# Three steps of a chunked recurrence moved between the phases of its last tiles, and selection rounds moved out from between its last steps

## The edit

Steps 1, 2 and 3 of the walk need only the results of tiles 0 and 1 (chunks 1 to 3 with their `M`, `N` and `r`). They move from the end of the stage into the phases of tiles 2 and 3: step 1 behind `first_sum`, step 2 behind `inputs`, step 3 behind `across16`. They use PSUM banks that the tiles leave free at that place (`s_place`, `ys_place`), with waits for the copies that free them. Steps 4 to 7 stay at the end. The rounds of selection between the steps are taken out. One round more stands at the start of the stage (4 for 3), one more behind the phases of tiles 0 and 1 (6 for 5), and one fewer behind the first sums of tiles 2 and 3.

```diff
+    EARLY = 3
+    s_place = lambda q: {1: (3, 0), 2: (3, 1), 3: (0, 0)}.get(q, (2 + q % 2, 0))
+    ys_place = lambda q: {1: (7, 0), 2: (7, 1), 3: (4, 0)}.get(q, (6 + q % 2, 0))
+    step_tile = lambda place: m.ps[:, place[0], place[1] * C * HD:(place[1] + 1) * C * HD].rearrange("p (n f) -> p n f", f=HD)
...
             def across16(t):
                 j = t % 2
+                if t >= 2:
+                    pe.wait_ge(s["s_out"], 2)
+                    pe.wait_ge(s["ys_out"], 2)
...
                 pe.wait_ge(s["x0_out"], t + 1)
+                if t >= 2:
+                    pe.wait_ge(s["s_out"], EARLY)
+                    pe.wait_ge(s["ys_out"], EARLY)
                 product(bank(t, 2), w.ZB[j], w.X0[j]).then_inc(s["u0"], 1)
...
             def next_state(q):
+                if q == 1:
+                    pe.wait_ge(s["n_out"], 2)
+                    pe.wait_ge(s["r_added"], 2)
+                    pe.wait_ge(s["h2_out"], 3)
+                elif q == EARLY:
+                    pe.wait_ge(s["x0_out"], 3)
                 if q >= 2:
                     pe.wait_ge(s["s_out"], q - 1)
...
             def state_to_out(q):
                 t, c = q // 2, q % 2
-                if q >= 3:
+                if q == 1:
+                    pe.wait_ge(s["yv_out"], 2)
+                    pe.wait_ge(s["h2_out"], 4)
+                elif q == 2:
+                    pe.wait_ge(s["ys_out"], 1)
+                elif q == EARLY:
+                    pe.wait_ge(s["x0_out"], 4)
+                elif q >= EARLY + 3:
                     pe.wait_ge(s["ys_out"], q - 2)
-                elif q == 1:
+                elif q == EARLY + 1:
                     pe.wait_ge(s["yv_out"], STEPS)
...
                 for t in lanes:
                     first_sum(t)
+                if 2 in lanes:
+                    next_state(1)
+                    state_to_out(1)
                 for t in lanes:
                     eighths(t)
                 for t in lanes:
                     inputs(t)
+                if 2 in lanes:
+                    next_state(2)
+                    state_to_out(2)
                 for t in lanes:
                     sixteens(t)
                 for t in lanes:
                     across16(t)
+                if 2 in lanes:
+                    next_state(3)
+                    state_to_out(3)
...
-            for q in range(1, CHUNKS):
+            for q in range(EARLY + 1, CHUNKS):
                 if q + 1 < CHUNKS:
                     next_state(q)
...
+            def step(q):
+                now = slice(64 * q, 64 * q + 64)
+                if q == 1:
+                    dve.wait_ge(s["n_out"], 2)
+                    dve.wait_ge(s["yv_out"], 2)
+                if q + 1 < CHUNKS:
+                    dve.wait_ge(s["s_made"], q)
+                    nc.vector.tensor_tensor(state(q + 1), s_bank(q), of_chunk(w.N, q), ALU.add).then_inc(s["s_out"], 1)
+                dve.wait_ge(s["ys_made"], q)
+                nc.vector.tensor_tensor(w.v[:, :, now], w.v[:, :, now], ys_bank(q), ALU.add).then_inc(s["ys_out"], 1)
+
             for t in (0, 1):
                 decayed(t)
-            select.rounds(dve, 3)
+            select.rounds(dve, 4)
...
-                select.rounds(dve, 2)
+                    select.rounds(dve, 2)
+                else:
+                    step(1)
+                    select.rounds(dve, 1)
                 for t in lanes:
                     dve.wait_ge(s["z1_out"], t + 1)
                     added(w.ZA[t % 2], w.ZB[t % 2], t, "z2", "z2_out")
                 select.rounds(dve, 2)
+                if 2 in lanes:
+                    step(2)
                 for t in lanes:
                     dve.wait_ge(s["z2_out"], t + 1)
                     added(w.ZB[t % 2], w.ZA[t % 2], t, "z3", "z3_out")
                 select.rounds(dve, 2)
+                if 2 in lanes:
+                    step(3)
...
                 if 0 in lanes:
-                    select.rounds(dve, 5)
+                    select.rounds(dve, 6)
...
-            for q in range(1, CHUNKS):
-                t, now = q // 2, slice(64 * q, 64 * q + 64)
-                if q + 1 < CHUNKS:
-                    dve.wait_ge(s["s_made"], q)
-                    nc.vector.tensor_tensor(state(q + 1), s_bank(q), of_chunk(w.N, q), ALU.add).then_inc(s["s_out"], 1)
-                dve.wait_ge(s["ys_made"], q)
-                nc.vector.tensor_tensor(w.v[:, :, now], w.v[:, :, now], ys_bank(q), ALU.add).then_inc(s["ys_out"], 1)
-                select.rounds(dve, 1)
+            for q in range(EARLY + 1, CHUNKS):
+                step(q)
             select.rounds(dve, 3 * Select.ROUNDS)
```

More of the change, by code:

```diff
@@ L2585, in rwkv_recurrence_stage @@
     ident = lambda c: m.ident[half(c), half(c)]
-    s_bank = lambda q: m.ps[:, 2 + q % 2, 0:C * HD].rearrange("p (n v) -> p n v", v=HD)
-    ys_bank = lambda q: m.ps[:, 6 + q % 2, 0:C * HD].rearrange("p (n t) -> p n t", t=HD)
+    EARLY = 3
+    s_place = lambda q: {1: (3, 0), 2: (3, 1), 3: (0, 0)}.get(q, (2 + q % 2, 0))
+    ys_place = lambda q: {1: (7, 0), 2: (7, 1), 3: (4, 0)}.get(q, (6 + q % 2, 0))
+    step_tile = lambda place: m.ps[:, place[0], place[1] * C * HD:(place[1] + 1) * C * HD].rearrange("p (n f) -> p n f", f=HD)
+    s_bank = lambda q: step_tile(s_place(q))
+    ys_bank = lambda q: step_tile(ys_place(q))
     of_chunk = lambda M, q: three64(M[q // 2])[:, 3 * (q % 2):3 * (q % 2) + 3, :]
```

## What the kernel has to compute

```
def step(S, inp):
    r_t, w_t, k_t, v_t, a_t, b_t = inp
    sa = jnp.einsum('bhvk,bhk->bhv', S, a_t)
    S = S * w_t[:, :, None, :] + sa[..., None] * b_t[:, :, None, :] + v_t[..., None] * k_t[:, :, None, :]
    return S, jnp.einsum('bhvk,bhk->bhv', S, r_t)
```

## Baseline

| what | value |
|---|---|
| median of 3 runs | 3755.46 us |
| lowest and highest run | 3755.22 and 3755.9 us |
| span of the profiled execution, first to last instruction | 3752.9 us |
| PE busy | 3593.5 us, 96% of the span |
| DVE busy | 2070.7 us, 55% |
| ACT busy | 1419.9 us, 38% |
| POOL busy | 104.8 us, 3% |

### Profiler output for the unedited kernel

The page is one execution under the profiler, slowest core; times in us unless marked ns, Lnnn a source line. Parts: engine busy times, 40 slices in busy tenths (PEclk is TensorE's granted clock), DMA queues, the critical chain, the costliest instruction groups (busy, mean ns, idle before and its releaser), DMA issues. The chain is left out here.

```text
span 3752.9 us, 61356 instructions
## 1 busy us (share of the span) xinstructions
PE 3593.5 (96%) x26204; PEld 3104.7 (83%) x26204; DVE 2070.7 (55%) x3438; ACT 1419.9 (38%) x2273; POOL 104.8 (3%) x159
## 2 busy tenths in 40 slices
PE   8999999899999998999997899999999997899998
PEld 8999999788899997888776578888888875668886
DVE  7767653544476636443479564444443468664443
ACT  6844332544453324232333343223322343343222
POOL 0000000111000000000001100000000001100000
PEclk9999999999899999999998999999999998999999
DMA  3233232222223332333310023333333320013332
GB/s 134 79 96 91 91 89 83 73 69 74 80 63 96 88 94 78 100 93 98 105 45 3 23 79 102 99 94 98 98 97 94 108 62 2 24 62 98 99 95 74
DMA packets 86847, 303.19 MB, mean 81 GB/s; under 512 B 9632, under 2 KB 9760, under 8 KB 86320
## 3 DMA queue, kind: packets, MB, share of 16 engines
q1 hardware_dynamic: 86576, 299.28, 26.1%
HBM read 297.11 MB, written 2.13 MB: 80 GB/s over the span
## 5 line engine op out<-in xcount | busy, mean ns | idle before, releaser
L690 DVE TENSOR_TENSOR two_w_lo<-one_raw,two_w_hi 128x1024 fp32r<-128x1024 f32 (+1 forms) x334 | 400.5, 1199 | 773.8 <-ACT two_w_hi L682 770.7
L705 PE MATMUL psum<-two_x_hi,two_w_hi 128*128 128x512 f32 x1768 | 695.6, 393 | 1.2 <-DVE two_rows L1353 0.9
L705 PE MATMUL psum<-two_x_hi,two_w_lo 128*128 128x512 f32 x1768 | 688.5, 389 | 0.0
L705 PE MATMUL psum<-two_x_lo,two_w_hi 128*128 128x512 f32 x1768 | 687.9, 389 | 0.0
L682 ACT CAST two_w_hi<-one_raw 128x1024 fp32r<-128x1024 f32 (+1 forms) x334 | 342.2, 1026 | 835.1 <-PE psum L705 828.5
L705 PEld LDWEIGHTS psum<-two_x_hi,two_w_hi 128*128 128x128 f32 x1768 | 331.8, 188 | 84.7 <-issue 15.5
L2139 PE MATMUL psum<-one_x_hi,one_w_hi 128*128 128x264 f32 (+1 forms) x1376 | 391.8, 285 | 7.8 <-DVE one_x_lo L790 7.3
L705 PEld LDWEIGHTS psum<-two_x_lo,two_w_hi 128*128 128x128 f32 x1768 | 331.9, 188 | 70.7 <-issue 2.4
L2139 PE MATMUL psum<-one_x_lo,one_w_hi 128*128 128x264 f32 (+1 forms) x1376 | 390.0, 283 | 0.0
L705 PEld LDWEIGHTS psum<-two_x_hi,two_w_lo 128*128 128x128 f32 x1768 | 331.8, 188 | 69.9
L2139 PE MATMUL psum<-one_x_hi,one_w_lo 128*128 128x264 f32 (+1 forms) x1376 | 389.6, 283 | 0.0
(11 more groups left out here) (510 smaller groups left out, 6686.8 us busy)
## 6 DMA issues: line engine op xcount, KB each, us to landing
one_raw<-in_swi_in SPq DMA_DIRECT2D x172, 512.0 KB, 3.5
one_raw<-in_ffn_in SPq DMA_DIRECT2D x88, 512.0 KB, 3.8
one_raw<-in_swi_out SPq DMA_DIRECT2D x64, 448.0 KB, 3.3
one_raw<-in_mix_in SPq DMA_DIRECT2D x54, 512.0 KB, 3.6
one_raw<-in_attn_w SPq DMA_DIRECT2D x32, 512.0 KB, 3.9
one_raw<-in_swi_out SPq DMA_DIRECT2D x32, 512.0 KB, 3.5
one_raw<-in_ffn_out SPq DMA_DIRECT2D x32, 448.0 KB, 3.3
one_raw<-in_lru_w SPq DMA_DIRECT2D x24, 512.0 KB, 5.3
```

The source lines that it names most:

```text
L690: self.nc.vector.tensor_tensor(lo, self.m.raw[:, u % self.RAW, 0:self.cols(u)], hi.bitcast(FP32), ALU.subtract).then_inc(self.s["w_lo"], 1)
L705: last = self.nc.tensor.matmul(self.m.ps[:, bank, :], a[:, w], b[:, k0 + k, :], start=(start and k == 0 and q == 0), stop=(stop and k == n ...
```

## Timing with the edit

About level: a run takes 0.25% more time than it did.

The changed kernel takes 3763.56 us, median of 9 runs (3758.94 to 3771.12), the kernel before 3755.9 us beside it (9 runs, 3752.17 to 3759.38). The ratio is 1.0025, 95% interval 1.0017 to 1.0033, so the change costs 9.4 us (6.4 to 12.4); the two medians alone lie 7.7 us apart. The forecast was +6.4 us and 3761.8 us, range 3757.5 to 3767.0.

What follows compares the result with a forecast made beforehand. VectorE was taken to bound the recurrence at the stage's start and between pairs, PE the transitions. Terms 3.02 + 1.67 + 1.0 - 0.32 + 1.4 - 0.4 = +6.4 us gave 3761.8 us, range 3757.5 to 3767.0.

Steps and rivals of the forecast that it cites:

- One more round at the start: Start of the stage: the fourth round delays the first masked copy by its whole 1.51 us a pass, +3.02 us.
- The clock falls in the widened gap: Rival: PE's wait for the first masked copies grows, its clock halves behind it; 2.0 us a pass, 3763.8 or 3765.8; chance 0.25.
- last sign of being wrong: The prediction called itself wrong if a half clock stretches PE's first products of the stage; it decides from 1.2 us extra.
- One more round between the pairs: Between tiles 0, 1 and tiles 2, 3: a sixth round costs 1.25 us in the first pass, 0.42 in the second, +1.67.
- Three steps in the phases: Phases of tiles 2 and 3: steps 1 and 2 mostly hidden in PE's idle time, step 3 paid; +0.5 a pass, +1.0.
- The tail: End of the stage: four steps, then five rounds and the closing mask, 9.58 us for 9.74; -0.16 a pass, -0.32.
- Instruction supply: Last transitions: PE's stops, read as coming every 128 matmuls, fall on other matmuls; -0.4 us, bounds plus and minus 3.
- The hand-over: Start of the next stage: PE, idle some 5.8 us before it, runs longer at half clock; 0.7 a pass, +1.4 us.
- the early delay is not taken in: Rival denied here: PE is held by instruction supply, so the two extra rounds cost about half of 4.7 us; 3758.5; chance 0.18.
- steps 1 and 2 are not paid in full: Rival denied here: the moved steps do not fit PE's idle time, each pass pays 2.2 us, not 0.5; 3765.1; chance 0.08.
- the next stage starts behind the last round: Against the rival that the next stage starts while VectorE finishes the five last rounds: 5.2 us a pass back, 3751.5; chance 0.04.

Runs made afterwards that it cites:

- the second comparison: The changed kernel, unedited, measured again against the kernel before: ratio 1.0033 (1.0020 to 1.0045), +12.4 us.
- the early steps alone: The changed kernel with every selection round where the kernel before has it, three left behind the last step: 0.9999 of the kernel before, -0.4 us.
- every round hidden: The changed kernel with three rounds at the start, five between the pairs, the others moved to where VectorE waits for PE: 0.9964 of the kernel before, -13.5 us.

## Looking back

### Why the prediction held, and where it did not

The median falls 1.8 us above the predicted time and inside the range. But by the ratio the change costs 9.4 us where the forecast's sum was 6.4, over the 0.2% that the prediction named (its chances gave 0.59 to within, 0.39 to slower); the second comparison, with +12.4, says the same. So the time lies in the range, while one part of the mechanism was wrong. Step by step:

- **One more round at the start**, +3.02: measured 1.51 in each pass. Right.
- **The clock falls in the widened gap**: left out of the sum, held as a rival with 0.25. This is the step that failed, and by the prediction's own last sign of being wrong: a half clock stretched the products. The rival happened, in both passes of both profiles of the changed kernel. Its price was set at 2.0 us a pass and measures 1.55 (3.06 less 1.51); 6.4 + 3.1 gives +9.5, the measured total, though other terms moved as well (below), so that this close fit is in part luck. The argument against it was that pauses of 2.22 and 1.13 us left the clock whole. They do, but the new pause was 3.72, and no pause inside the stage that the rows showed was as long; the start of the stage, behind 9.72 us of pause, did run at half clock. Nor had shorter pauses always left the clock whole: in its first pass the same profile shows a granted clock of 0.54 and 0.56 over the sixteens and the products behind them, with pauses of 2.09 and 1.22 us in front of them (see "Not foreseen"). The Trainium skill, "TensorE: Matmul & The Clock Gate", section "HAM oscillation — how this bites in real kernels", has long waits between bursts of matmuls throttle the engine again. The trace agrees here, with the pause of 3.72 us and the squares at 1.14 us for 0.92; the fall itself came a little into the squares, since the granted clock still reads 1.00 in the pause.
- **One more round between the pairs**, +1.67: tile 2's copy in the first pass 1.25 later (2.91 at the adds ahead of it, 4.16 behind), tile 3's in the second 0.33 (4.68 and 5.01): 1.58.
- **Three steps in the phases**, +1.0: from those copies to the M add of tile 3 +0.15 and +1.07, together 1.2. Step 3 is paid as said (0.70 us, no idle behind it). The sum agrees but is not shown: the kernel before itself differs by 1.31 and 0.28 us over this stretch between its two profiles, and the four ways to set one profile of each kernel against the other give 1.2 to 3.1 us. The kernel with the early steps alone gives +0.90 and +0.76 for the same stretch, with one round more than the changed kernel.
- **The tail**, -0.32: 9.60 us in the first pass for a forecast of 9.58, and 9.74 before. That this fits is luck: 0.42 of it is the stop inside step 4, which the next term counts. Without it the tail is 9.18, and 9.25 in the second pass, since VectorE's adds of the last steps follow each other by 1.03 us and not 1.13: about -0.5 a pass instead of -0.16. That four steps alone would save, and the five rounds give it back, is shown by the kernel without those rounds.
- **Instruction supply**, -0.4: the stops fell where the count put them: 0.31 and 1.55 us in the transitions and 0.42 in step 4, in place of 1.84 and 1.55, in the first pass; 0.98 and 1.28 in the second, in place of 1.51 and 0.56. That is 0.9 us less; the second profiles of both kernels give 1.1 less, though without a stop in step 4. The places and lengths are shown; that the supply of instructions is the reason is the prediction's reading, which no run tests.
- **The hand-over**, +1.4: PE idles 5.84 us, as said. The stage behind took 98.3, 95.3, 98.2 and 95.5 us in the two profiles of the changed kernel (mean 96.8), and 94.6, 94.5, 97.8 and 96.3 in those of the kernel before (95.8): 1.0 a pass for a forecast of 0.7, from values that scatter by more. Over all fourteen profiles the ten stages behind a pause of 4.2 us or more took 97.1 us in the mean, the eighteen behind 1.4 us or less 95.8, with single stages from 93.1 to 98.7. So some cost of the long pause is likely, and its size stays open.
- **Not foreseen**: in the second pass the fourth sums come another 1.64 us later, behind sixteens that ran at half clock. The kernel with the early steps alone loses 1.50 us at the same place, and up to there it is the kernel before; so this is not the change's doing, or not shown to be. The kernel before has the same loss in its own first pass: there the fourth sums come 36.68 us into the pass, in the second 35.22. Its products behind the sixteens, timeline of PE in both passes:

```profile
2022.16 1.54 PE L2640 MATMUL psum<-identity,two_work 64*64 64x64 f32 x24 [1.22 <-DVE two_work L2882]
...
3170.08 0.92 PE L2640 MATMUL psum<-identity,two_work 64*64 64x64 f32 x24 [2.22 <-DVE two_work L2882]
```

The passes were to be 109 to 110 and 108 us long; they are 109.2 and 112.2. The second one's excess of 4.2 us is mostly the gap's 1.55, the 1.64 of the fourth sums, and 0.57 more in the steps' phases. The first one paid the gap's 1.55 as well; that it is no longer than forecast is luck, as behind it some 1.4 us less were lost than forecast, most of that (0.9) between the M add of tile 3 and the next stage. The other rivals did not happen: the early delay is not taken in (it reaches the fourth sums whole), steps 1 and 2 are not paid in full (1.2 to 3.1 us in both passes, for 4.4), and the next stage starts behind the last round.

So where did the gain of the early steps go? With every round hidden it shows in the profiles, 4.9 and 4.4 us a pass from the copy of tile 2 on; in the times it stays open (-13.5 us with early steps, -9.8 without, and the intervals overlap). In the changed kernel it was spent on where the rounds went. Six rounds had stood between the late steps and one at the place that step 1 took; of these seven, two went where PE waits for VectorE (4.6 us in both passes, and 3.1 for the clock) and five behind the last step (4.9 us a pass), though VectorE idles over 5 us a pass in the last transitions (3.57 and 1.67 us, 2.51 and 3.23).

### What to carry to other kernels

When a step is moved, ask what it was hiding, and give that work a new place where its engine waits for another; a round in such a place cost nothing that showed here, the same round ahead of a copy that PE waits for costs its full length. And price a widened pause of PE by what follows it as well: here 1.5 us of wait took another 1.55 us in clock. That pauses of 2.22 and 1.13 us had left the clock whole did not say that a pause of 3.72 would.

### What the runs showed of the chip

Fourteen profiles hold 28 passes. PE's pause in front of the first squares was 3.37 to 3.77 us in ten of them, and in all ten the granted clock fell to half within the squares. In the other eighteen it was 2.84 us or less (or filled with matmuls), and in none of these did it fall there. Where PE came to full clock later, the pause was shorter by as much: 2.84 and 2.75 us in two passes that had the fourth round too. Filling 2.42 us of the pause kept the clock where the unfilled pause lost it, though PE still paused 1.37 us.

The length of a pause alone does not decide. At the sixteens of tiles 0 and 1, or in the products right behind them, 23 of the 28 passes have half clock, with no pause of PE over 2.22 us there; in the other five the clock stayed whole behind the same 2.09 us.

Other half clock is no more bound to the work: the unedited stage behind a pass took between 93.1 and 98.7 us in 28 samples, and the longer ones have the lower granted clock (93.1 at 0.96, 98.7 at 0.91). To give its first products full clock moved the loss instead of removing it in one of two stages.
